# A hybrid encoder step: phases with barriers merged into one instruction stream

### Which function is being tuned?

```python
h = rms_norm(xp, norm_pre[l])
q_sb, k_sb, v_sb, gate_sb, q_r, k_r, v_r, gate_r = project(h, w_in[l], pos_p)
...
z = jnp.einsum('bqhd,bkhd->bhqk', q.astype(jnp.float32), k.astype(jnp.float32)) * (HEAD_DIM ** -0.5)
...
log_keep = jnp.where(strict, jax.nn.log_sigmoid(-z), 0.0)
later = lax.cumsum(log_keep, axis=3, reverse=True) - log_keep
a = jnp.where(strict, jnp.exp(log_beta + later), 0.0)
return jnp.einsum('bhqk,bkhd->bqhd', a.astype(v.dtype), v)
...
scores = jnp.einsum('bihd,bjhd->bhij', qf, kf) * intra[None]
o = jnp.einsum('bhij,bjhe->bihe', scores, vf)
o = o + jnp.einsum('bihd,bhde->bihe', qf, sf) * decay_read.T[None, :, :, None]
...
y = jnp.concatenate([y_sb, y_r], axis=-1)
return jnp.einsum('bte,ed->btd', y, w_out)
...
xp = xp + rms_norm(out, norm_post[l])
```

### What was edited?

The barriers go. One step list per stream weaves the attention of a superblock with the in-projection of the next one and with retention steps (`RET_QUOTA` per superblock); the output projection of the first stream is woven with the norm of the second. The sample attention becomes a fifth superblock of every head of the second stream (64 new keys, then 4 streams of 16 key blocks). Outputs of the branches go to a DRAM tensor `ytd` and are read back tile by tile for the output projection. Weights go through three slots instead of two, loaded as slots come free; the output weights use these slots and two tiles of their own. PSUM is shared out anew: two score banks (three before), one bank for the attention output (two before), one ring of three banks for every projection, gate and norm, two for the retention; the output projection rotates through five (eight before).

```diff
+RET_QUOTA = ({0: 1, 1: 3, 2: 5, 3: 7}, {0: 1, 1: 3, 4: 4, 2: 4, 3: 5})
...
-        emit(("barrier", up("bar")))
...
+    def load_next(slot, after):
+        if queue:
+            key = queue.pop(0)
+            slot_of[key] = slot
+            if key[0] == "wo":
+                emit(("woload", key[1], key[2], slot, after))
+            else:
+                use_of[key] = up(f"wuse{slot}")
+                emit(("wload", key[0], key[2], slot, after))
+
...
+    def retention(seq):
+        ntiles = NTT + seq
         todo = [(h, tt) for h in range(NH) for tt in range(ntiles)]
-        k0 = at("k")
-        cnt["k"] = k0 + len(todo)
...
+                for part in range(4):
+                    emit(("qkv", tt, part, n, wkey(key)))
+                    c = 0.65
+                    if part == 2:
+                        c += out_step(i)
+                    if part < 3:
+                        yield c, False
+                emit(("rot", h, tt, k, n))
+                yield 0.65, True
...
+            A = pre(inproj(seq, nxt[0], nxt[1])) if nxt else iter(())
+            ca = (4.4 if nxt[1] == 4 else 14.1) if nxt else 0.0
+            cb_ = quota[I] * 3.915 if h + I > 0 else 0.0
+            cb_ += debt[0]
...
+            for bi, b in enumerate(blks):
+                nb = blks[bi + 1] if bi + 1 < L else (plans[si + 1][0] if nxt else None)
+                if bi == L - 1 and A_live:
+                    if cur[0] == "B":
+                        doneB += finish(ret, cur)
+                    for c in A:
+                        pass
+                    A_live = False
+                    cur[0] = None
+                if nb is not None:
+                    z(nb)
+                sk = skt(h, bi + 1) if I == 4 and bi + 1 <= 3 else None
+                for halfslot in range(2):
+                    cw += wts[bi] / 2
+                    tb_ = cb_ * cw / tot
+                    ta = max(ca * min(1.0, cw / (tot - wts[-1])), 0.01)
+                    if sk is not None:
+                        pull(sk)
+                    while True:
+                        goA = A_live and doneA < ta and not (bi == 0 and halfslot == 0 and seq + si > 0)
+                        goB = B_live and doneB < tb_
+                        if cur[0] == "A":
+                            goA, goB = goA, False
+                        elif cur[0] == "B":
+                            goA, goB = False, goB
+                        if not goA and not goB:
+                            break
+                        if goA and (not goB or doneA * tb_ <= doneB * ta):
+                            c = pull(A)
+                            if c is None:
+                                A_live = False
+                            else:
+                                doneA += c[0]
+                                cur[0] = None if c[1] else "A"
+                        else:
+                            c = pull(ret)
+                            if c is None:
+                                B_live = False
+                            else:
+                                doneB += c[0]
+                                cur[0] = None if c[1] else "B"
+                    if sk is not None:
+                        pull(sk)
+                    if cdef:
+                        ep()
+                    if halfslot == 0:
+                        cum(b)
+                        if prev is not None:
+                            av(prev)
+                if sk is not None:
+                    for c in sk:
+                        pass
+                prev = b
+            debt[0] = cb_ - doneB
...
+    def out_projection(seq, mixed):
+        ntiles = NTT + seq
+        emit(("estart", seq, at("blk"), at("attn"), at("k"), at("ktr"), at("proj")))
         for tt in range(ntiles):
+            A = norm_tile(1, tt) if mixed else iter(())
+            w = 128 if tt < NTT else NS
+            if tt == 0:
+                emit(("exload", seq, tt, at("e") + 1))
             if tt + 1 < ntiles:
-                emit(("xeload", seq, tt + 1, e0 + tt + 2))
-            emit(("merge", seq, tt, up("e"), at("wout")))
-        emit(("barrier", up("bar")))
-
-    g = 1
-    for seq in range(2):
-        ws = seq == 1
-        phase_a(seq, ws)
-        phase_c(seq, ws, g)
-        phase_d(seq, ws, g + NH)
-        g += 2 * NH
-        if ws:
-            phase_s()
-        phase_e(seq, ws)
+                emit(("yload", seq, tt + 1))
+            e = up("e")
+            for c in range(4):
+                emit(("emm", seq, tt, c, e))
+                if c in (0, 1):
+                    next(A, None)
+            for _ in A:
+                pass
+            emit(("merge", seq, tt, e))
+            if tt + 1 < ntiles:
+                emit(("exload", seq, tt + 1, e + 1))
+        if mixed:
...
+    order = []
+    for h in range(NH):
+        order += [("sb", 0, h), ("ret", 0, h)]
+    order += [("wo", 0, 0), ("wo", 0, 1)]
+    order += [("sb", 1, 0), ("ret", 1, 0)]
+    for h in range(1, NH):
+        order += [("sb", 1, h), ("ret", 1, h)]
+    order += [("wo", 1, 0), ("wo", 1, 1), ("wo", 1, 3)]
+    queue.extend(order)
+    for slot in range(3):
+        load_next(slot, None)
+
...
+    ret0 = retention(0)
+    run_attention(0, ret0, lambda h: (0, 1, 2, 3), with_norms)
+    emit(("yload", 0, 0))
+    for _ in ret0:
+        pass
+    out_projection(0, True)
+    for slot in (slot_of["wo", 0, 0], slot_of["wo", 0, 1]):
+        load_next(slot, ("e", 4 * at("e")))
+    emit(("s_start",))
+    for si in range(2):
+        emit(("cache", "k", si, 0))
+        emit(("cache", "v", si, 0))
+    ret1 = retention(1)
+    run_attention(1, ret1, lambda h: (0, 1, 4, 2, 3) if h else (0, 1, 2, 4, 3), plain)
+    emit(("yload", 1, 0))
+    for _ in ret1:
+        pass
+    out_projection(1, False)
...
+    ytd = nc.dram_tensor("ytd", [2, NTT + 1, 128, NDC, 128], BF16, kind="Internal").ap()
...
+    PB = [pb[3], pb[4], pb[7]]
+    EB = [pb[0], pb[1], pb[2], pb[5], pb[6]]
+    trb = pb[6].bitcast(BF16)[:, 0:384]
+    ktb = pb[6].bitcast(BF16)[:, 512:1024]
+    scb, ub = pb[5][:, 0:128], pb[5][:, 128:256]
+    ob = [pb[5][:, 256:384], pb[5][:, 384:512]]
...
+            elif kind == "zs":
+                _, si, n, t, i_ = s
+                sl = si % 4
+                pe.wait_ge(S("kt_done"), t)
+                pe.wait_ge(S("a_done"), n - 2)
+                for j in range(16):
+                    i = mm(pb[n % 2][:, j * 16:(j + 1) * 16], KTs[:, j * 128:(j + 1) * 128], qTb[i_ % 2][:, sl * 16:(sl + 1) * 16],
+                           start=j == 0, stop=False, skip_group_check=True)
...
+            elif kind == "emm":
+                _, seq, tt, c, e = s
                 w = 128 if tt < NTT else NS
-                pe.wait_ge(S("wo"), 64 * wo)
-                for c in range(4):
-                    u = 4 * n - 3 + c
-                    pe.wait_ge(S("etf_done"), u - 8)
-                    for mc in range(NDC):
-                        i = mm(pb[(u - 1) % 8][0:w, :], yT[:, mc, tt * 128:tt * 128 + w], Wo[:, mc, c * 512:(c + 1) * 512],
-                               start=mc == 0, stop=mc == NDC - 1)
-                    i.then_inc(S("e_mm"), 1)
+                u = 4 * e - 3 + c
+                pe.wait_ge(S(f"yi{(e - 1) % 2}"), 16 * ((e - 1) // 2 + 1))
+                pe.wait_ge(S(f"wo{c}"), 16 * (seq + 1))
+                pe.wait_ge(S("etf_done"), u - 5)
+                for mc in range(NDC):
+                    i = mm(EB[(u - 1) % 5][0:w, :], yin[(e - 1) % 2][:, mc, 0:w], wo_in[seq, c][:, mc, :],
...
+                    dma(out=ytd[seq, I * 4:I * 4 + 4, :, h, :].rearrange("t p c -> p t c"), in_=y.rearrange("p (t c) -> p t c", t=4)
+                        ).then_inc(stored("ys"), 16)
...
+                dma(out=yin[(e - 1) % 2][:, :, 0:w], in_=ytd[seq, tt, :, :, 0:w]).then_inc(S(f"yi{(e - 1) % 2}"), 16)
```

More of the change, by code:

```diff
@@ L78 @@
 GAM = _consts()[3]
+A_RING = (range(3), range(2))
 class Arena:
@@ new lines, in schedule, with wkey, norm_tile @@
+    queue = []
+    slot_of, use_of = {}, {}
+    def load_next(slot, after):
[7 more added lines that the diff above has]
+                emit(("wload", key[0], key[2], slot, after))
+    def wkey(key):
+        return slot_of[key], use_of[key]
+    def norm_tile(seq, tt):
+        ntiles = NTT + seq
+        nb = len(A_RING[seq])
+        if tt == 0:
+            for t2 in range(nb - 1):
+                emit(("xload", seq, t2))
+        if tt + nb - 1 < ntiles:
+            emit(("xload", seq, tt + nb - 1))
+        a = up("a")
+        for half in range(2):
+            n = up("proj")
+            emit(("norm", seq, tt, half, n, a, axn_at.get((seq, tt - 2, half), 0)))
+            axn_at[seq, tt, half] = n
+            yield 0.45, True
@@ new lines, in schedule, with fm @@
+    axn_at = {}
+    q_at, kt_at, kv_at, gc_at, first_of, last_of, m_of = {}, {}, {}, {}, {}, {}, {}
+    sbi, g_n = {}, {}
+    def fm(seq, h, tb, kind, key):
```

(209 more changed lines are left out.)

1606 lines of the change are left out of this document (818 added, 788 removed).

### What did one profiled run look like?

One profiled execution on the slowest core, in us unless ns is written; L12 is line 12 of the kernel. 1 busy time (PEld: TensorE's weight loads), 2 busy tenths in 40 slices (PEclk: granted clock), 3 DMA queues, 4 the chain that ended last, 5 costly groups with the idle time before them and its releaser, 6 DMA issues.

```text
span 4346.5 us, 72160 instructions; the slowest of 8 cores (4285.8 to 4346.5 us)
## 1 busy us (share of the span) xinstructions
PE 3288.5 (76%) x21040; PEld 1894.6 (44%) x21040; DVE 1496.2 (34%) x3820; ACT 2103.0 (48%) x4680; POOL 650.5 (15%) x904
## 2 busy tenths in 40 slices
PE   2788888887888884894588888887888879434398
PEld 2444444443444552343355455454444445323144
DVE  4333433432333432124243343343333333312022
ACT  5366666665444552125266666666444444322122
POOL 0000000000222221231000000000222221222033
PEclk9999999998999997996799999999999989755699
DMA  6333333333345335445522222221443342699633
GB/s 175 43 40 38 38 39 40 40 40 41 49 48 63 51 48 93 125 155 199 54 41 36 40 40 38 38 35 21 67 60 55 52 60 44 72 127 131 123 150 135
DMA packets 548218, 302.38 MB, mean 70 GB/s; under 512 B 407744, under 2 KB 534720, under 8 KB 535104
## 3 DMA queue, kind: packets, MB, share of 16 engines
q0 software_dynamic: 412800, 117.45, 29.3%
q1 hardware_dynamic: 135040, 180.30, 13.4%
HBM read 343.84 MB, written 71.30 MB: 96 GB/s over the span
## 4 chain that ended last, share of the span: by engine, by line
PE 54%; ACT 13%; issue 13%; DVE 7%; POOL 5%; DMA 4%; another core or an unknown queue 3%; ACTq 1%; DVEq 1%; POOLq 0%; SPq 0%
PE pb L799 11%; PE pb L615 10%; PE pb L669 9%; PE pb L594 8%; PE pb L677 4%; PE pb L641 2%; PE pb L655 2%; PE pb L644 2%; PE pb L631 2%; DMA arena<-rope 2%; ACT arena L861 2%; DMA arena<-w_in 2%; ACT arena L851 1%; POOL arena L1259 1%
## 5 line engine op out<-in xcount | busy, mean ns | idle before, releaser
L669 PE MATMUL pb<-arena 128*128 128x384 bf16 (+1 forms) x4224 | 776.3, 340 | 8.0 <-DVEq L1002 7.4
L594 PE MATMUL pb<-arena 128*128 128x256 bf16 x4096 | 542.8, 283 | 77.2 <-DMA arena<-w_in 77.2
L799 PE MATMUL pb<-arena 128*128 128x512 bf16 (+1 forms) x2112 | 461.3, 382 | 126.8 <-DMA arena<-w_out 126.8
L669 PEld LDWEIGHTS pb<-arena 128*128 128x128 bf16 (+1 forms) x4224 | 414.7, 102 | 286.1 <-issue 57.6
L615 PE MATMUL pb<-arena 128*128 128x512 bf16 (+1 forms) x2432 | 517.6, 357 | 14.3 <-DVE arena L1040 13.0
L861 ACT ACTIVATE arena<-pb 128x512 bf16<-128x512 f32 (+3 forms) x640 | 337.4, 527 | 338.4 <-PE pb L644 262.7
L594 PEld LDWEIGHTS pb<-arena 128*128 128x128 bf16 x4096 | 410.4, 101 | 173.0 <-issue 79.8
L1232 POOL DMA_DIRECT2D arena<-w_in x128 | 147.4, 1171 | 2029.6 <-PE pb L603 781.3
L855 ACT ACTIVATE arena<-arena 128x512 bf16<-128x512 f32 (+3 forms) x640 | 362.0, 566 | 111.0 <-DVE arena L1077 20.8
L799 PEld LDWEIGHTS pb<-arena 128*128 128x128 bf16 (+1 forms) x2112 | 208.4, 99 | 379.3 <-issue 134.4
L1077 DVE TENSOR_TENSOR arena<-arena 128x512 bf16<-128x512 bf16 (+3 forms) x576 | 218.4, 379 | 390.0 <-PE pb L644 338.2
(11 more groups left out here) (138 smaller groups left out, 3978.3 us busy)
## 6 DMA issues: line engine op xcount, KB each, us to landing
arena<-xp SPq DMA_DIRECT2D x64, 1024.0 KB, 5.3
arena<-w_in POOLq DMA_DIRECT2D x128, 512.0 KB, 16.0
arena<-rope SPq DMA_DIRECT2D x264, 128.0 KB, 2.1
yp<-arena SPq DMA_DIRECT2D x32, 1024.0 KB, 3.9
kp<-arena SPq DMA_DIRECT2D x128, 128.0 KB, 1.9
vp<-arena SPq DMA_DIRECT2D x128, 128.0 KB, 2.0
arena<-w_out POOLq DMA_DIRECT2D x8, 2048.0 KB, 41.1
arena<-ck POOLq DMA_DIRECT2D x32, 512.0 KB, 16.1
```

The source lines that it names most:

```text
L594: i = mm(pb[6 + (n - 1) % 2][:, u * 256:(u + 1) * 256], hT[:, dc, tt * 128:(tt + 1) * 128], wcols(g)[:, dc, 128:384], start=dc == 0, stop= ...
L669: i = mm(pb[(k - 1) % 2][0:w, 0:384], hT[:, dc, tt * 128:tt * 128 + w], wcols(g)[:, dc, 0:384], start=dc == 0, stop=dc == NDC - 1)
L799: i = mm(pb[(u - 1) % 8][0:w, :], yT[:, mc, tt * 128:tt * 128 + w], Wo[:, mc, c * 512:(c + 1) * 512], start=mc == 0, stop=mc == NDC - 1)
```

### What were the times without the change?

| | us |
|---|---|
| time, median of 3 runs | 4323.38 (4309.35 to 4340.97) |
| the profiled execution, its own time | 4348.06 |
| its span on the slowest core | 4346.5 |
| TensorE busy, all of the span | 3288.5 (76%) |
| TensorE busy in the output projections alone | 461.3 |
| ScalarE / VectorE / GpSimd busy | 2103.0 (48%) / 1496.2 (34%) / 650.5 (15%) |
| TensorE time put down to waits for `w_out` loads | 126.8 |
| the same for the norm's VectorE, `w_in` loads, cached keys | 117.5, 77.2, 70.6 |

### Faster or slower?

Change in run time: +11.3%.

The changed kernel takes 4815.86 us (median of 4 runs) against 4317.06 us: it is slower, by a ratio of 1.113 (95% interval 1.1059 to 1.1201). Some executions on this chip had a die at a lower clock and are left out of every comparison here; undisturbed, the changed kernel took 4796.44, 4806.88 and 4824.85 us, and those of the kernel before lay at 4309 to 4341 us. The profiled execution took 4824.85 us.

The account below looks back on a forecast made before the run. TensorE was taken to carry the kernel: 461 us output projection, 3078 us for the rest at 90% busy, 55 us for first frames and weights and 25 us of turns sum to 3619 us; predicted 3620, range 3460 to 3880 us.

Parts of the forecast that it names:

- 90% busy: In everything but the output projections, the remaining 2770 us of TensorE work runs at 90% busy, taking 3078 us.
- The matmuls' own length: Over the whole kernel, TensorE's work stays at some 3230 us once sample and norm matmuls run at full clock.
- The edges: At phase edges, weights load ahead and the second norm is hidden; 55 us remain for first frames and weights, 25 for turns.
- The weave itself: Sample attention and retention as filler between attention blocks cover one branch's latency with the other's matmuls, busier than either phase alone.
- The rival: Two score banks and one three-bank ring stall in-order TensorE at every weave: 72% busy, whole 4390 us; slower-by-over-1% chance 0.05.

### Why was the prediction wrong?

The forecast was 3620 us, with a 92% chance of faster; the kernel became 11% slower, 4816 us.

**The main cause.** TensorE takes its matmuls in order, and it was stopped again and again by an instruction whose input stood too late in the order of another engine. The largest of these stops came with the rewrite: the mask of a block's diagonal weights, on VectorE, was put behind the carry add of the next block, which itself may not start before TensorE's sums issued just ahead. The value product waited for it 328.4 us in 253 stops, against 17.0 us in 16 stops before. With the mask alone put back the kernel took 4544 and 4578 us (ratio 1.055), 246 of the 487 us between the change at 4807 us and the kernel before at about 4320.

The second is older than the change: a retention step's transposes stand straight behind the scaling on ScalarE that they read. That cost 140.1 us of waits in the kernel before, in the same order of steps, and 222.4 us in the weave. With the transposes alone moved the kernel took 4656 us (1.0755), with mask and transposes moved 4384 us (1.0162). These two moves make up 423 of the 487 us, with the same matmuls and the same buffers in another order. But only the mask is an undoing of the change. The transposes' move takes away 175 us of waits where the change had added 82, and so makes up for other waits that the change lengthened: the norm's transposes (117.5 to 246.8 us) and the score product (47.3 to 169.6 us).

**The step that failed: 90% busy.** The forecast gave the streams, which are everything but the output projections, 2770 us of matmuls at 90% busy, on the ground that one branch's matmuls would cover the other's latency. The 90% was worked out from no row; the phases before had 82% and 84%. In the streams TensorE was busy 75% of the time. Over the whole kernel the forecast left TensorE 3619 - 3230 = 389 us idle, and it was idle 1280 us. Ready matmuls cover a latency only if they stand ahead of the waiting instruction in TensorE's own order: at one stop in the first stream eight matmuls of the in-projection stood right behind the value product, and TensorE was idle for 1.79 us. That the mask had moved from the block's own step to the next one's product could have been read from the two kernels, and was not.

**The matmuls' own length.** The forecast took 3230 us, supposing full clock in an unbroken stream. They took 3543.5 us, 255 us more than before, for all but the same count: the stops of the four costliest kinds alone were 632, and the granted clock fell from 0.95 in the phases before to 0.91 and 0.88 in the streams. The two levels are 1.2 and 2.4 GHz, so a row below 1.00 is a share of time at the lower one. Even the output projection, unbroken before at 1.00, shows it: with the norm woven in, it stopped for 5.39 us at a tile and ran at 0.90.

**The edges.** That the loads and barriers at the phases' edges would go was right: the waits for output weights, 126.8 us, are gone. But the idle time there fell only from 516 us (start, turns, sample phase and output projections) to 343 us, where the forecast left 80 us (55 at the start, 25 at the turns). Of it 246.8 us are the norm's transposes waiting for normed rows, half at the start and half under the first output projection, where the forecast had the norm for nothing. Splitting that norm's work from its transposes, on top of the two moves above, took 72 us off.

**The weave itself** was rightly judged: with all retention put behind the attention, mask and transposes left as changed, the kernel took 5078 us in its one run, 271 us more than woven.

**The rival** was half right. It named stops of an in-order TensorE at every weave, which is what happened, at 75% busy where it said 72%; its 4390 us still fell short, as it too had the matmuls at 3230 us and the edges at 80 us. It blamed two score banks instead of three and the one ring for every projection, and the late mask was in neither. The banks do bind: with a third one, taken from the ring of the projections, the score product's wait of 309.7 us was gone, but the in-projection then waited for banks, and the kernel was slower, 4384 to about 4450 us behind the two moves and 4807 to about 4905 us without them. So this bank was no cure; what a third bank would bring that no other ring gives up was not tried. Issuing the score product half a slot later with two banks, behind mask, transposes and norm, brought some 100 us instead, and the whole to 0.9737 of the kernel before.

**What stays open.** The best of these orders took about 4210 us, still 590 us over the forecast. It was not tried whether more moves of this kind would bring it, or whether a larger PSUM share, which no bank was free for, is needed. Nor was it tried what the transposes' move brings in the kernel before, which has the same wait; without that, how much of the 0.9737 is due to the merging is not known.

### What carries over to other kernels?

When streams are merged into one in-order list, go through each instruction of the busiest engine and ask what stands between it and its producer, on both engines' queues: a producer queued behind something that waits for the busiest engine itself makes a round trip, and filler behind the consumer covers none of it. Keep at least the distance that the tuned phases had: a mask issued one block later on a side engine cost 246 us, more than the 126.8 us that the barriers' output weights had cost. And look at the tuned phases' own distances too, as an old short one can cost more in the merged list. Where several rings share a full PSUM, try moving the instruction before you move a bank.

### What did the runs show of the hardware that was not expected?

Short stops cost twice: with many of them, the granted clock of the matmuls around them is lower. The stops for the mask were 1.3 us on average (328.4 us in 253). The same stretch of the first stream in the changed kernel, and with the mask put back and the transposes moved:

```profile
300.00:1700.00 1400.00, 1059.94 (x6110) 583.98 (x6109) 508.31 (x1405) 687.60 (x1442) 145.92 (x245) 0.91 0.34 44
```

```profile
300.00:1700.00 1400.00, 1132.14 (x6816) 649.64 (x6932) 576.49 (x1596) 784.39 (x1648) 159.12 (x274) 0.95 0.39 51
```

With most of these stops gone the clock is back at the 0.95 of the phases before, from 0.91. Over the whole kernel, the 128x384 product of the retention took a mean of 340 ns in the kernel before and 365 ns in the changed one, and the 128x512 product of the output projection 382 and 402 ns. Groups of the page after (mean ns of one behind the busy time):

```profile
L1063 PE MATMUL pb<-arena 128*128 128x384 bf16 (+1 forms) x4224 | 945.9, 365 | 3.1 <-DVE arena L1462 1.7
...
L1150 PE MATMUL pb<-arena 128*128 128x512 bf16 (+1 forms) x2112 | 504.6, 402 | 34.8 <-DMA arena<-ytd 20.6
```

So putting the mask back took 94 us off TensorE's busy time as well (3543.5 to 3449.3 us, with all 21072 matmuls in both traces).
